# Attention's first unit beside the last key chunk of a transformer block

## The chip, the cores and the metric

The kernel runs on one NeuronCore of a Trainium2 chip. The metric is the device time of one execution, in microseconds (us). A kernel's time is the median of its runs. A profile records one execution, instruction by instruction.

The engines run their own instruction queues in order and meet through semaphores: TensorE (PE: products and transposes), VectorE (DVE), ScalarE (ACT), GpSimd (POOL) and SyncE (SP, which issues most transfers). TensorE writes its results to PSUM, eight banks of 128 x 512 floats; everything else works on SBUF, the memory on the chip.

## The reference

One block on 1024 tokens of width 1024 in float32. The part that matters here is the mixer, in three branches whose outputs are normalized, joined and projected:

```python
h = rms_norm(x, g_pre_mix[l])
proj = h @ w_in[l]
u_ssm, qkv_dsa, qkv_fox, f_logit = jnp.split(proj, offsets, axis=-1)
y_ssm = s5_mixer(u_ssm, ...)              # a state recurrence with a gate: g * sigmoid(g @ w_glu + b_glu)
y_dsa = dilated_attention(q * scale, k, v)      # 6 heads of 64
y_fox = forgetting_attention(q * scale, k, v, log_f)   # 6 heads of 64
mixed = jnp.concatenate([rms_norm(y_ssm, ...), rms_norm(y_dsa, ...), rms_norm(y_fox, ...)], axis=-1)
x = x + rms_norm(mixed @ w_out[l], g_post_mix[l])
```

Behind it stands a feed-forward part, `silu(gate) * up` and its down projection. It isn't touched.

## The kernel before

Products are made from float32 operands split in a high part (rounded to the type TensorE reads) and a low part (the rest): high by high, high by low and low by high. So each operand needs a copy on ScalarE for the high part and a subtraction on VectorE or GpSimd for the low one.

**Query and key chunks.** The queries and keys of all heads are made in 12 chunks of 128 output columns (`C_FFN` is 12); chunk `c` has kind `c % 4` (queries and keys of the dilated attention, then those of the forgetting one) and holds a pair of heads. TensorE makes a chunk as two halves of 24 products of 128x512 (`chunk_products`, lines 512 to 514), even chunks into PSUM banks 0 and 1, odd ones into banks 2 and 3. VectorE scales a half out of its bank (`evacuate_qk`, L1385; semaphore `evacuated`), ScalarE makes its high part (`qk_high_parts`, L950), GpSimd its low part (`qk_low_parts`), and SyncE stores both to a scratch in device memory (`qk_store`; semaphores `qk_out`). Between the chunks stand the steps of the state recurrence, in banks 4 to 7; its tiles lie in the same region of SBUF in which attention's tiles come later.

**Attention.** For head `i` and kind `j` (0 dilated, 1 forgetting) there are four units of 256 queries, in the order `ORDER = (3, 0, 2, 1)`. I call one `(i, j)` a half head: four units. GpSimd first loads the half head's queries and keys back from the scratch, five transfers (`stage`, L1934, semaphore `staged`). A unit goes: TensorE's scores (`scores`, L2208 to L2211) for two rows of queries, into two PSUM banks each; VectorE adds the bias and takes the row maximum (`row_max`, L1491); ScalarE takes the exponential (`exp_row`, L1006, into `pr`); TensorE transposes the result in pieces (`transposed`, L2227, into bank 4 or 5); ScalarE and VectorE split a piece in high and low part (`pt_high`, `pt_low`); TensorE multiplies by the values (`outputs`); VectorE writes the scaled rows into `ya` (`y_unit`). In the steady state the scores run two units ahead of the outputs (`bodies`). The first two units' scores, maxima and exponentials and the first two pieces stand ahead of it.

Attention begins behind the last chunk. TensorE waits for all chunks to be out of their banks and for `att_ready`, which VectorE raises twice, when it has scaled the recurrence's rows and when it has cleared the lower half of the tile `ql`. VectorE waits for all stores of queries and keys before it goes on with the third unit, because `ya` lies where their tiles lay. These are the lines on VectorE:

```python
            for g in ORDER[:2]:
                for r in range(QB):
                    row_max(0, 0, g, r)
            values_high(0, 0)
            for n in range(2):
                pt_low(0, *PIECES[n])

            for j in range(2):
                dve.wait_ge(qk_out[j], 2 * 16 * NH)
            bodies(dve, dve_unit)
```

The functions that the change touches, and what calls them:

## Time and profile before

| | us |
|---|---|
| median of 3 runs | 1245.16 |
| lowest and highest run | 1244.22, 1251.18 |
| span of the profiled execution, first to last instruction | 1245.6 |
| TensorE busy | 1199.0 |
| VectorE busy | 820.4 |
| ScalarE busy | 518.9 |
| GpSimd busy | 431.0 |

The profile gives no time for its execution besides the span. Times in rows are microseconds from the span's start unless marked ns. An engine's share counts the time in which an instruction of it ran, not how well it ran. PEld is TensorE's loading of weights, beside PE. The granted clock of TensorE is given as a share of full speed: 1.00 is 2.4 GHz, 0.50 is 1.2 GHz. In the chain of waits each piece was released by the one above it, or followed it on its engine; "issue" is time in which an engine waited for nothing that the profile shows. Line numbers in rows are those of the kernel before.

### The profile page before, as it was taken

What the parts mean: (1) busy time and instruction counts of PE and PEld (TensorE: products, weight loads), DVE (VectorE), ACT (ScalarE), POOL (GpSimd) and SP (SyncE); (2) the same over time, 40 slices, a digit from 0 to 9 for tenths busy, and PEclk for the clock granted to TensorE, in tenths of its full rate; (3) what the DMA queues carried; (4) which work ended last, traced back from release to release, by engine and by line L of the source; (5) the groups of instructions that cost most, each with busy time, mean ns of one, the idle gap of its engine ahead of it and who ended that gap; (6) DMA issues with size and microseconds to landing.
All of it is one profiled execution on the core that took longest, in us unless ns stands there. A gap on an engine that the chain in (4) does not pass through costs nothing.

```text
span 1245.6 us, 18792 instructions
## 1 busy us (share of the span) xinstructions
PE 1199.0 (96%) x6336; PEld 1016.8 (82%) x6336; DVE 820.4 (66%) x1379; ACT 518.9 (42%) x975; POOL 431.0 (35%) x392
## 2 busy tenths in 40 slices
PE   7999999989999998999999999999999999999996
PEld 6998888878888886888788888888878888888875
DVE  5524473267888886575686888866588758555585
ACT  6513111247777774344242333332233336433531
POOL 0089331143555630000624686766464400000000
PEclk9999999999999998999999999999999999999998
DMA  9242343276566522123312566563643249955641
GB/s 347 86 102 84 137 109 114 102 208 188 137 151 152 118 61 68 51 80 124 110 68 93 211 228 236 187 234 129 225 152 126 93 151 349 337 198 182 213 149 68
DMA packets 82391, 191.72 MB, mean 154 GB/s; under 512 B 21478, under 2 KB 21526, under 8 KB 81164
## 3 DMA queue, kind: packets, MB, share of 16 engines
q1 hardware_dynamic: 70220, 148.06, 34.3%
q0 software_dynamic: 11824, 42.04, 12.8%
q10 hardware_dynamic: 288, 0.85, 0.2%
q8 instruction: 35, 0.57, 0.2%
q14 instruction: 24, 0.20, 0.1%
HBM read 133.41 MB, written 56.91 MB: 153 GB/s over the span
## 4 chain that ended last, share of the span: by engine, by line
PE 85%; DVE 6%; ACT 3%; issue 3%; DMA 3%; SPq 0%; DVEq 0%; POOL 0%; ACTq 0%
PE ps L2373 9%; PE ps L2374 9%; PE ps L2375 9%; PE ps L2318 7%; PE ps L2392 5%; PE ps L2394 5%; PE ps L2393 5%; PE ps L512 4%; PE ps L514 4%; PE ps L513 3%; PE ps L2227 3%; PE ps L2346 2%; PE ps L2348 2%; PE ps L2347 2%; PE ps L2208 2%
## 5 line engine op out<-in xcount | busy, mean ns | idle before, releaser
L2392 PE MATMUL ps<-dn_hi 128*128 128x512 f32 x308 | 121.0, 393 | 1.8 <-DVE dn_lo L1223 1.7
L2393 PE MATMUL ps<-dn_lo,dn_hi 128*128 128x512 f32 x308 | 120.5, 391 | 0.0
L2394 PE MATMUL ps<-dn_hi,dn_lo 128*128 128x512 f32 x308 | 120.4, 391 | 0.0
L2373 PE MATMUL ps<-t_hi,s_hi 128*128 128x512 f32 x304 | 118.4, 390 | 0.5 <-DVE s_lo L1223 0.5
L2374 PE MATMUL ps<-t_lo,s_hi 128*128 128x512 f32 x304 | 118.3, 389 | 0.0
L2375 PE MATMUL ps<-t_hi,s_lo 128*128 128x512 f32 x304 | 118.3, 389 | 0.0
L1157 ACT ACTIVATE dn_hi<-rw 128x1024 fp32r<-128x1024 f32 x77 | 81.1, 1059 | 86.3 <-DMA rw<-wd_scratch 34.0
L1223 DVE TENSOR_TENSOR ev<-ps,ev 128x512 f32<-128x512 f32 x133 | 89.3, 683 | 41.2 <-PE ps L2375 41.0
L1223 DVE TENSOR_TENSOR dn_lo<-rw,dn_hi 128x1024 fp32r<-128x1024 f32 x77 | 91.8, 1219 | 26.2 <-ACT dn_hi L1157 25.4
L1223 DVE TENSOR_TENSOR ptl<-ps,pth 128x512 fp32r<-128x512 f32 (+1 forms) x120 | 76.2, 636 | 26.0 <-ACT pth L1016 24.5
L1122 ACT ACTIVATE s_hi<-s_sum 128x512 fp32r<-128x512 f32 x72 | 44.5, 628 | 116.3 <-PE ps L2375 66.7
L2373 PE MATMUL ps<-op_hi,s_hi 128*128 128x512 f32 x228 | 88.9, 390 | 1.5 <-DVE s_lo L1223 1.5
L2374 PE MATMUL ps<-ol,s_hi 128*128 128x512 f32 x228 | 88.8, 389 | 0.0
L2375 PE MATMUL ps<-op_hi,s_lo 128*128 128x512 f32 x228 | 88.8, 389 | 0.0
L1006 ACT ACTIVATE pr<-ps,nm 128x896 f32<-128x896 f32 (+3 forms) x96 | 71.1, 741 | 32.9 <-DVE nm L1491 32.1
L1223 DVE TENSOR_TENSOR s_lo<-s_sum,s_hi 128x512 fp32r<-128x512 f32 x72 | 63.3, 879 | 31.0 <-ACT s_hi L1122 30.9
L1825 POOL TENSOR_TENSOR op_f<-op_f 128x512 f32<-128x512 f32 x48 | 76.1, 1595 | 11.9 <-DMA op_f<-w_down 10.0
L2227 PE MATMUL ps<-ident,pr 128*128 128x128 f32 x432 | 74.3, 283 | 4.0 <-ACT pr L1006 3.1
L512 PE MATMUL ps<-op_hi,w_hi 128*128 128x512 f32 x192 | 75.3, 392 | 1.6 <-DVE fz L1369 1.6
L514 PE MATMUL ps<-op_hi,w_lo 128*128 128x512 f32 x192 | 74.8, 389 | 0.0
L513 PE MATMUL ps<-op_lo,w_hi 128*128 128x512 f32 x192 | 74.7, 389 | 0.0
L1016 ACT ACTIVATE pth<-ps 128x512 fp32r<-128x512 f32 (+1 forms) x120 | 66.1, 552 | 16.1 <-PE ps L2227 14.6
(306 smaller groups left out, 3102.2 us busy)
## 6 DMA issues: line engine op xcount, KB each, us to landing
rw<-hid_scratch SPq DMA_DIRECT2D x77, 256.0 KB, 3.8
op_f<-w_down POOLq DMA_DIRECT2D x11, 1024.0 KB, 6.9
wd_scratch<-op_f POOLq DMA_DIRECT2D x11, 1024.0 KB, 4.6
rw<-wd_scratch SPq DMA_DIRECT2D x44, 256.0 KB, 4.7
hid_scratch<-ol_f SPq DMA_DIRECT2D x10, 1024.0 KB, 5.1
w_raw<-w_stream SPq DMA_DIRECT2D x18, 512.0 KB, 4.0
raw_b<-w_stream SPq DMA_DIRECT2D x18, 512.0 KB, 6.3
rw<-w_down SPq DMA_DIRECT2D x33, 256.0 KB, 4.4
```

Of the source, the lines that this page charges most:

```text
L512: e.matmul(out, w_hi[:, j, k, :], x_hi[:, k, half(h)], start=k == 0, stop=False)
L513: e.matmul(out, w_hi[:, j, k, :], x_lo[:, k, half(h)], start=False, stop=False)
L514: last = e.matmul(out, w_lo[:, j, k, :], x_hi[:, k, half(h)], start=False, stop=k == nk - 1)
L1223: return dve.tensor_tensor(out, a, b, op)
L2227: last = pe.transpose(ps[:, 4 + slot % 2, n * P:(n + 1) * P], probs(g, r)[:, (2 * b + a) * P:(2 * b + a + 1) * P], ident[:])
L2318: last = pe.matmul(ps[:, 2 * (m % 2) + h, :], x[:, k, tok(m)], w[:, k, half(h)], start=first, stop=final)
L2373: pe.matmul(out, s_hi[:, j, k], x_hi[:, k, :], start=k == 0, stop=False)
L2374: pe.matmul(out, s_hi[:, j, k], x_lo[:, k, :], start=False, stop=False)
L2375: last = pe.matmul(out, s_lo[:, j, k], x_hi[:, k, :], start=False, stop=k == 3)
L2392: pe.matmul(out, a_hi, b_hi, start=k == 0, stop=False)
L2393: pe.matmul(out, a_hi, b_lo, start=False, stop=False)
L2394: return pe.matmul(out, a_lo, b_hi, start=False, stop=k == KH - 1)
```

## The change

The first unit (head 0, dilated, `ORDER[0]`, which is unit 3 with 7 and 8 blocks of 128 keys) is taken out of the opening that stands behind the chunks. Its scores now stand ahead of chunk 11, in banks 4 to 7 instead of 0 to 3, and its first two transposed pieces stand inside chunk 11's second half. Its exponentials go to a tile of their own, `pr_first`, over the dead tile `hs` of the recurrence. So that its bias table `lnc` can be loaded earlier, that tile changes its place and its load is issued at the recurrence's sum. GpSimd's `stage(0, 0)` waits for that sum too, instead of the squares of the gated rows. The clearing of `ql` moves up behind the sum with a semaphore of its own, and the scaling of the recurrence's rows (`ssm_scaled`) moves behind the first unit's maxima. ScalarE's copy of the last chunk's high part comes between the first unit and the second. VectorE's wait for all stores moves from the end of the opening to the first write of `ya`. A preload of ScalarE's function table is dropped.

```diff
@@ -247,8 +247,8 @@
-                     ("vs", [P, 2, NT, P], f32r), ("pth", [P, 4, 2 * QB * P], f32r),
-                     ("ptl", [P, 4, 2 * QB * P], f32r), ("vv", [P, 2, NT, DH], f32), ("lnc", [P, LNC_W], f32)],
+                     ("lnc", [P, LNC_W], f32), ("vs", [P, 2, NT, P], f32r), ("pth", [P, 4, 2 * QB * P], f32r),
+                     ("ptl", [P, 4, 2 * QB * P], f32r), ("vv", [P, 2, NT, DH], f32)],
...
+                    [("pr_first", [P, (2 * NT - 1) * P], f32)],
...
-        def score_banks(r):
-
-            return ps[:, 2 * r:2 * r + 2, :].rearrange("p b n -> p (b n)")
+        def score_banks(r, first):
+
+            at = 2 * r + (4 if first else 0)
+            return ps[:, at:at + 2, :].rearrange("p b n -> p (b n)")
...
             act.wait_ge(s5_dve, S5_DVE["y_sum"] + 1)
+            act.dma_start(lnc[:], lnc_dram).then_inc(lnc_in, 16)
             act.activation(yn[:], yn[:], ACT.Gelu_apprx_tanh).then_inc(s5_act, 1)
...
-            act.dma_start(lnc[:], lnc_dram).then_inc(lnc_in, 16)
             act.dma_start(vv[:, 0, :, :], v_dram[0]).then_inc(values_in[0], 16)
             rsqrt_act(act, nm_norm, ssy[:, 2, 0:NT], ssy[:, 1, 0:NT])
             qk_high_parts(10, 0)
-            qk_high_parts(11, 1)
...
-            act.preload_act_table_set("natural_log_exp_and_others")
-            for g in ORDER[:2]:
-                for r in range(QB):
-                    exp_row(0, 0, g, r)
+            for r in range(QB):
+                exp_row(0, 0, ORDER[0], r)
             for n in range(2):
                 pt_high(0, *PIECES[n])
+            qk_high_parts(11, 1)
+            for r in range(QB):
+                exp_row(0, 0, ORDER[1], r)
...
+            dve.memset(ql[DH:P].bitcast(f32), 0.0).then_inc(ql_zero, 1)
             steps(dve, 8, 10, qk_step, peel=2)
...
-            tt(yn[:], yn[:], ssy[:, 2, 0:NT].unsqueeze(2).to_broadcast((P, TS, SSM_W)),
-               ALU.mult).then_inc(att_ready, 1)
-            dve.memset(ql[DH:P].bitcast(f32), 0.0).then_inc(att_ready, 1)
-            evacuate_qk(11, 5, 1)
+
+            def ssm_scaled():
+
+                tt(yn[:], yn[:], ssy[:, 2, 0:NT].unsqueeze(2).to_broadcast((P, TS, SSM_W)),
+                   ALU.mult).then_inc(att_ready, 1)
...
+                if is_first(i, j, g):
+                    for n in range(2):
+                        dve.wait_ge(qk_out[n], 2 * 16 * NH)
                 dve.wait_ge(yt_mm, u + 1)
...
-            for g in ORDER[:2]:
-                for r in range(QB):
-                    row_max(0, 0, g, r)
+            for r in range(QB):
+                row_max(0, 0, ORDER[0], r)
             values_high(0, 0)
+            ssm_scaled()
             for n in range(2):
                 pt_low(0, *PIECES[n])
-
-            for j in range(2):
-                dve.wait_ge(qk_out[j], 2 * 16 * NH)
+            evacuate_qk(11, 5, 1)
+            for r in range(QB):
+                row_max(0, 0, ORDER[1], r)
             bodies(dve, dve_unit)
...
-            pool.wait_ge(s5_act, S5_ACT["y_ssm_sq"] + 1)
-            for j in range(2):
-                stage(0, j)
-                qk_low_parts(10 + j, j)
+            pool.wait_ge(s5_dve, S5_DVE["y_sum"] + 1)
+            stage(0, 0)
+            qk_low_parts(10, 0)
+            stage(0, 1)
             values_low(0, 0)
+            qk_low_parts(11, 1)
...
-            steps(pe, 10, 12, qk_step)
-
-
-            pe.wait_ge(s5_dve, S5_DVE["glu_sum"] + 1)
-            pe.wait_ge(evacuated, 2 * C_FFN)
+            qk_step(10, 5, 0, 10)
...
-            pe.wait_ge(att_ready, 2)
-            for g in ORDER[:2]:
-                for r in range(QB):
-                    scores(0, 0, g, r)
-            for n in range(2):
-                transposed(0, *PIECES[n])
+            pe.wait_ge(ql_zero, 1)
+            pe.wait_ge(s5_dve, S5_DVE["glu_sum"] + 1)
+            for r in range(QB):
+                scores(0, 0, ORDER[0], r)
+
+            def first_transposed(h, k):
+
+                if h == 1 and k in (KT // 4, KT // 2):
+                    transposed(0, *PIECES[k // (KT // 4) - 1])
+
+            chunk_products(pe, C_FFN - 1, 1, op_hi, op_lo, before=first_transposed)
+            pe.wait_ge(evacuated, 2 * C_FFN)
+            for r in range(QB):
+                scores(0, 0, ORDER[1], r)
             bodies(pe, pe_unit)
...
+            pe.wait_ge(att_ready, 1)
             for n in range(EARLY):
                 ssm_transposed(n)
```

On TensorE, the place is the end of the last chunk in the kernel before. `qa`, `ql` and `ks` are the staged queries (high and low part) and keys, `op_hi` and `op_lo` the normalized input, `w_hi` and `w_lo` the chunk's weights; in brackets stand the semaphores that a row waits for.

```order
L514 MATMUL ps<-op_hi,w_lo 128x512
L457 REGISTER_ALU
L457 COMPARE_AND_BRANCH
L2208 MATMUL ps<-ks,qa 128x512 [waits att_ready,staged0,evacuated,s5_dve]
L2209 MATMUL ps<-ks,ql 128x512
L2208 MATMUL ps<-ks,qa 128x384
L2209 MATMUL ps<-ks,ql 128x384
```

The same place of TensorE in the changed kernel, between chunks 10 and 11:

```order
L515 MATMUL ps<-op_hi,w_lo 128x512
L2220 MATMUL ps<-ks,qa 128x512 [waits staged0,s5_dve,ql_zero]
L2221 MATMUL ps<-ks,ql 128x512
L2220 MATMUL ps<-ks,qa 128x384
L2221 MATMUL ps<-ks,ql 128x384
...
L513 MATMUL ps<-op_hi,w_hi 128x512 [waits evacuated,w_split]
L514 MATMUL ps<-op_lo,w_hi 128x512
L515 MATMUL ps<-op_hi,w_lo 128x512
```

The first scores have moved ahead of the 48 products of chunk 11, and their wait for the first staging (`staged0`) with them.

On GpSimd, the place is the first staging in the kernel before; the first row is the low part of chunk 9.

```order
L1825 TENSOR_TENSOR qk_lo<-qko,qk_hi 128x1024 [waits qk_high]
L1934 DMA qa<-qk_scratch 64x1024 [waits s5_act,qk_out1,qk_out0]
L1934 DMA qa<-qk_scratch 64x1024
L1934 DMA ks<-qk_scratch 64x1024 x2
L1934 DMA ql<-qk_scratch 64x1024
```

The same place of GpSimd in the changed kernel:

```order
L1840 TENSOR_TENSOR qk_lo<-qko,qk_hi 128x1024 [waits qk_high]
L1949 DMA qa<-qk_scratch 64x1024 [waits s5_dve,qk_out1,qk_out0]
L1949 DMA qa<-qk_scratch 64x1024
L1949 DMA ks<-qk_scratch 64x1024 x2
L1949 DMA ql<-qk_scratch 64x1024
```

The staging keeps its place behind the low part of chunk 9; only the semaphore of its first transfer is another.

On VectorE, the place is the wait for all stores in the kernel before (`qk_out0`, `qk_out1`), at the third unit's first maximum; `ps` with `nm` is a row maximum.

```order
L1491 ISA ps,nm<-ps,lnc 128x256 [waits qk_done,lnc_in]
L1491 ISA nm 128x1
L1476 CAST vs<-vv 128x8x64 [waits values_in0]
L1223 TENSOR_TENSOR ptl<-ps,pth 128x512 [waits pt_high_done] x2
L1491 ISA ps,nm<-ps,lnc 128x640 [waits lnc_in,qk_done,qk_out0,qk_out1]
```

The same wait of VectorE in the changed kernel, at the first write of `ya`:

```order
L1503 ISA ps,nm<-ps,lnc 128x512 [waits qk_done,lnc_in]
L1503 ISA nm 128x1
L1232 TENSOR_TENSOR ya<-ps,rden 128x2x64 [waits yt_mm,rden_done,qk_out1,qk_out0]
L1517 RECIPROCAL rden<-den 128x2 [waits exp_done]
L1503 ISA ps,nm<-ps,fb 128x896 [waits lnc_in,qk_done,fb_in]
```

The wait has moved from the third unit's first maximum to the first unit's rows, behind the maxima of all four units of the first half head.

## Rows read from the trace of the kernel before

**Rows 1.** The page's first part: busy us, share of the span, instructions.

```profile
PE 1199.0 (96%) x6336; PEld 1016.8 (82%) x6336; DVE 820.4 (66%) x1379; ACT 518.9 (42%) x975; POOL 431.0 (35%) x392
```

**Rows 2.** Busy time by stretch: length, each engine, granted clock, DMA share, GB/s.

```profile
261.60:272.60 11.00, 11.00 (x49) 8.79 (x47) 6.19 (x9) 2.65 (x4) 9.31 (x11) 1.00 1.13 299
272.60:278.90 6.30, 2.98 (x13) 2.26 (x13) 3.39 (x7) 5.00 (x8) 2.37 (x1) 0.89 1.27 269
278.90:284.30 5.40, 5.40 (x24) 5.11 (x23) 2.99 (x8) 2.20 (x6) 2.17 (x2) 0.50 1.02 410
```

**Rows 3.** Chain that ended last, at attention's start: start, us, what.

```profile
272.64 0.70 DVE qko L1385
273.37 1.07 ACT qk_hi L950
274.51 2.38 POOL qk_lo L1825
276.91 6.30 DMA qk_scratch<-qk_lo
283.37 0.83 DVE ps L1491
```

**Rows 4.** Timeline of TensorE: start, us, line, output<-inputs, form, idle before.

```profile
261.56 0.39 PE L512 MATMUL ps<-op_hi,w_hi 128*128 128x512 f32 x1
...
272.22 0.39 PE L514 MATMUL ps<-op_hi,w_lo 128*128 128x512 f32 x1
273.44 0.47 PE L2208 MATMUL ps<-ks,qa 128*128 128x512 f32 x1 [0.83 <-issue]
...
275.03 0.39 PE L2209 MATMUL ps<-ks,ql 128*128 128x512 f32 x1
...
278.94 1.91 PE L2227 MATMUL ps<-ident,pr 128*128 128x128 f32 x8
280.50 0.78 PE L2208 MATMUL ps<-ks,qa 128*128 128x512 f32 x1
...
298.84 0.48 PE L2208 MATMUL ps<-ks,qa 128*128 128x512 f32 x1
...
315.57 0.48 PE L2208 MATMUL ps<-ks,qa 128*128 128x512 f32 x1
```

**Rows 5.** Timeline of GpSimd: first staging, and one with little beside it.

```profile
257.06 2.61 POOL L1825 TENSOR_TENSOR qk_lo<-qko,qk_hi 128x1024 fp32r<-128x1024 f32 x1 [19.13 <-ACT qk_hi L950]
261.38 1.07 POOL L1934 DMA_DIRECT2D qa<-qk_scratch  x2 [1.72 <-ACT mb L986]
...
263.42 0.57 POOL L1934 DMA_DIRECT2D ql<-qk_scratch  x1
...
342.85 1.10 POOL L1934 DMA_DIRECT2D qa<-qk_scratch  x2
...
344.92 0.57 POOL L1934 DMA_DIRECT2D ql<-qk_scratch  x1
```

**Rows 6.** Tile `ql`, from issue to landing: issues at 263.42, then 344.92.

```profile
DMA to landing us min/median/max: 8.2/8.2/8.2
...
DMA to landing us min/median/max: 5.8/5.8/5.8
```

**Rows 7.** Two later stretches at half clock, columns as in rows 2.

```profile
486.87:492.50 5.63, 5.63 (x13) 4.43 (x14) 4.10 (x6) 0.00 (x0) 0.00 (x0) 0.50 0.03 11
...
1209.30:1212.70 3.40, 3.40 (x8) 2.73 (x9) 3.00 (x5) 2.83 (x9) 0.00 (x0) 0.50 0.00 0
```

**Rows 8.** Timeline of VectorE: second unit's maximum, first write of `ya`.

```profile
277.72 0.30 DVE L1491 CUSTOM_DVE_ANT_0 ps<-ps,lnc 128x128 f32<-128x128 f32 x1 [0.67 <-PE ps L2209]
...
291.32 0.29 DVE L1223 TENSOR_TENSOR ya<-ps,rden 128x128 f32<-128x128 f32 x1
```

**Rows 9.** Timeline of ScalarE: end of the first unit's exponentials, second unit's first.

```profile
278.10 0.19 ACT L1006 ACTIVATION_READ_ACCUMULATOR pr<-ps,nm 128x1 f32 x1
278.19 0.36 ACT L1006 ACTIVATE pr<-ps,nm 128x128 f32<-128x128 f32 x1
278.44 0.20 ACT L1006 ACTIVATION_READ_ACCUMULATOR pr<-ps,nm 128x1 f32 x1
```

More of the change, by code:

```diff
@@ L171, in block_kernel @@
                              "pt_high_done", "pt_low_done"))
-        pv_done, ot_done, yt_mm, rden_done, y_done, att_ready = (sem(n) for n in (
-            "pv_done", "ot_done", "yt_mm", "rden_done", "y_done", "att_ready"))
+        pv_done, ot_done, yt_mm, rden_done, y_done, att_ready, ql_zero = (sem(n) for n in (
+            "pv_done", "ot_done", "yt_mm", "rden_done", "y_done", "att_ready", "ql_zero"))
         y_att_sq, tile_scaled, mix_mm, mix_high, mix_split = (sem(n) for n in (
@@ L287, in block_kernel @@
              "z"))
-        t1_raw, t4_raw = r3["t1_raw"], r3["t4_raw"]
+        t1_raw, t4_raw, pr_first = r3["t1_raw"], r3["t4_raw"], r3["pr_first"]
         r4 = region("chunk_region", 24 * KB + 4 * TS * (SSM_W + NH) + 64,
@@ L842, in width, with is_first, probs @@
             return (QB * g + r + 1) * P
-        def probs(g, r):
+        def is_first(i, j, g):
+            return isinstance(i, int) and i == 0 and j == 0 and g == ORDER[0]
+        def probs(g, r, first):
             q_ = QB * g + r
+            if first:
+                return pr_first[:, r * (NT - 1) * P:r * (NT - 1) * P + width(g, r)]
             at = P * q_ * (q_ + 1) // 2
@@ L1005, in exp_row @@
                 act.wait_ge(row_max_done, u * 2 + (r + 1))
-                act.activation(probs(g, r), score_banks(r)[:, 0:width(g, r)], ACT.Exp, scale=-1.0,
+                first = is_first(i, j, g)
+                act.activation(probs(g, r, first), score_banks(r, first)[:, 0:width(g, r)], ACT.Exp, scale=-1.0,
                                bias=nm[:, g, r:r + 1], accum_out=den[:, g, r:r + 1]).then_inc(exp_done, 1)
@@ L1490, in row_max @@
                 dve.sem_inc(dve_waited, 1)
-                dve.tensor_tensor_reduce(out=score_banks(r)[:, 0:w], in0=score_banks(r)[:, 0:w], in1=bias,
+                scored = score_banks(r, is_first(i, j, g))[:, 0:w]
+                dve.tensor_tensor_reduce(out=scored, in0=scored, in1=bias,
                                          scale=-1.0, scalar=3e38, op0=ALU.add, op1=ALU.min,
@@ L2186, in _ @@
             last.then_inc(s5_pe, 1)
-            steps(pe, 10, 12, qk_step)
-            pe.wait_ge(s5_dve, S5_DVE["glu_sum"] + 1)
-            pe.wait_ge(evacuated, 2 * C_FFN)
+            qk_step(10, 5, 0, 10)
             def scores(i, j, g, r):
-                u, w = unit(i, j, g), width(g, r)
+                u, w, first = unit(i, j, g), width(g, r), 4 if is_first(i, j, g) else 0
                 if g == ORDER[0] and r == 0:
@@ L2205, in scores @@
                     n = min(HALF, w - b * HALF)
-                    out, key = ps[:, 2 * r + b, 0:n], slice(b * HALF, b * HALF + n)
+                    out, key = ps[:, first + 2 * r + b, 0:n], slice(b * HALF, b * HALF + n)
                     masked = j == 1 and b == (w - 1) // HALF
@@ L2227, in transposed @@
                     last = pe.transpose(ps[:, 4 + slot % 2, n * P:(n + 1) * P],
-                                        probs(g, r)[:, (2 * b + a) * P:(2 * b + a + 1) * P], ident[:])
+                                        probs(g, r, is_first(i, j, g))[:, (2 * b + a) * P:(2 * b + a + 1) * P],
+                                        ident[:])
                 last.then_inc(pt_mm, 1)
```

## Prediction

> **What bounds the kernel now.** I read the page's first part, then busy time by stage around the change, then the chain of waits there, then the timelines of TensorE and of GpSimd. TensorE is busy for 96% of the span [rows 1], so what the change can save lies where TensorE idles or runs slowly. That is one place: chunk 11 of the query and key projections (the last key chunk) is dense, the next 6.3 us hold only 2.98 us of TensorE work, and the 5.4 us after that are full but at a granted clock of 0.50 [rows 2]. The chain of waits names what stands behind it: the copy out of the last chunk, its high part, its low part, then the store of the low part, 6.30 us long, and only then the row maximum of the third attention unit at 283.37 us [rows 3]. On TensorE's timeline the last chunk starts at 261.56 and its last product at 272.22, so 48 products take 0.227 us each; the first unit's scores start at 273.44 and the third unit's at 280.50 [rows 4]. The same scores stand at 298.84 and 315.57 in the next two half heads (one head of one attention kind): the first half head takes 18.34 us, the next 16.73. The opening therefore costs 7.9 us from the end of the chunk (272.6) to the third unit's scores, and 1.6 us more in the first half head.
>
> **The change, part by part.** What is taken off the stretch behind the chunk is the first unit's scores (1.8 us, 273.44 to the step after 275.03) and eight transposes (278.94 to 280.50 at half clock, 1.56 us; about 0.8 us at full clock, an estimate) [rows 4]. They are not saved: they run ahead of and inside chunk 11. Saved are the waits between them.
>
> *When the first scores can start.* This is the term that decides. TensorE works in order, and the first scores now stand ahead of chunk 11, with a wait for the five staging transfers of queries and keys. Before, those transfers had the whole of chunk 11 to land. GpSimd issues them behind the low part of chunk 9, which runs from 257.06 for 2.61 us; the wait that is relaxed (from the squares to the recurrence's sum) removes only GpSimd's idle 1.72 us, so the first issue moves from 261.38 to 259.7 [rows 5]. The last of the five was issued at 263.42 and landed 8.2 us later [rows 6]: 10.2 us after the first issue. A staging with little beside it, at 342.85 to 344.92 with 5.8 us to landing, takes 7.9 [rows 5, 6]. Those are the bounds. The bias table's load leaves this stretch, the store of chunk 9's low part enters it, and one load of values stays; so the traffic is nearer the first case, and I take 9.5. The scores then start at 269.2 (267.6 to 269.9), while chunk 10 ends at 261.6: TensorE, and chunk 11 behind the waiting scores, stand still for 7.6 us.
>
> *Until the chunk ends.* Scores 1.8, chunk 48 x 0.227 = 10.9, transposes 0.8, the tail of the last product 0.2: 13.7 us at full clock, to 282.9. The first transposes stand 30 products, 6.8 us, behind the scores. Before, the first unit's second exponential was read out at 278.29, 3.0 us behind the end of its scores [rows 4, 9], so the maxima and exponentials are covered by 3.8 us; if they were not, the transposes would wait and each microsecond would count. VectorE's scaling of the recurrence's rows (moved behind the first maxima) and the memset of the query tile's lower half (moved under chunk 8) lie in idle time of VectorE.
>
> *The clock.* An idle stretch like this one is followed by slow products. The dense stretch from 486.87 stayed at 0.50 for 5.63 us, the one at 1209.30 for 3.40 us with 8 products, 0.425 us each, against 0.227 [rows 7]. So 0.47 of each slow microsecond is lost. I take 4.8 us of it, since the wait here is longer than the one before 1209 and the work behind it denser than that at 487: 2.2 us (1.6 to 2.6). The chunk then ends at 285.1. The Trainium skill, "TensorE: Matmul & The Clock Gate", section "HAM oscillation — how this bites in real kernels", speaks against a change of this kind: an array that waits for data is throttled, and each new burst begins at half rate. It prices the loss at half of the throttled time, 2.4 us here, an estimate by that page; the sum would be 0.2 us longer. The trace agrees on the two levels; that this particular gap triggers it no run has shown yet.
>
> *Behind the chunk.* The last chunk's second half leaves its bank in 0.8 us, as before (272.6 to 273.44). The second unit's scores follow, but ScalarE first makes the last chunk's high part, 1.07 us [rows 3], then the exponential, which took 0.45 us with its accumulator read (278.19 to 278.64) [rows 9]. VectorE's row maximum of 0.30 us [rows 8] fits beside that copy. The third unit's scores wait for this exponential: 0.8 + 1.1 + 0.5 + 0.1 = 2.5 us after the end, at 287.6 against 280.50, so 7.1 us later. From there the first half head should run as the second, without half clock and without the store wait: 1.6 us come back [rows 4]. The sum is 7.1 - 1.6 = 5.5 us.
>
> *The store wait.* It moves to the first rows of output, whose write stands at 291.32 [rows 8]. In the new order that is some 9.2 us behind the third unit's scores, 11.7 us behind the chunk's end; the store lands 10.6 us behind it (276.91 + 6.30 against 272.6) [rows 3]. It is covered by 1.1 us; later landings would hold VectorE's queue, with the following maxima behind it, one for one. The skipped preload of ScalarE's function table and the third GpSimd low part, which now comes behind the values' low part, cost nothing: both lie under TensorE's products, and the low part needs the end of the chunk anyway.
>
> The profile's span is 1245.6 us, 0.4 us above the median of the runs, 1245.16; the page names nothing outside the span. Attention and all behind it follow TensorE, so the shift stays: 1245.16 + 5.5 = 1250.7 us.
>
> **The rivals.**
> - *The staging lands early.* If the five transfers were there when chunk 10 ends, the gap and the slow products go, and 7.6 + 2.2 us with them: 5.5 - 9.8 = -4.3, 1240.9 us. It decides at a landing of 263.7 with the slow clock, 265.9 without: 4 to 6.2 us behind the first issue. The lone staging's 7.9 and GpSimd's place in line, both in rows, speak against it. 0.06.
> - *A short gap.* The lone landing, 7.9 us, and the 3.40 us slow stretch: 5.5 - 1.6 - 0.6 = 3.3, 1248.5 us. For it speaks that the bias table is out of the way; against it the key stores. 0.18.
> - *The clock falls a second time.* Behind the chunk TensorE idles for about 1.9 of 2.5 us, and in the trace of before it idled 3.3 of 6.3 us and fell [rows 2]. Another 3.40 us stretch at 0.47 is 1.6 us: 7.1, 1252.3 us. With the late landing and nothing won back in the first half head it is 5.5 + 0.7 + 0.4 + 1.6 + 1.6 = 9.8, 1255.0 us. 0.20 together.
>
> **How the numbers follow.** The forecast has 0.56, spread from about 1249 to 1253. About 0.5% (6.2 us) is what a measurement here tells from no change, and the forecast lies just inside it: of its 0.56 I put 0.34 inside and 0.22 beyond. With the short gap inside, and 0.18 of the second fall's 0.20 beyond, that gives faster 0.06, same 0.54, slower 0.40. The range of 1247.3 to 1254.2 leaves out the early landing, half the tails of the forecast and the worst of the second fall, under 0.2 in all.
>
> **What would show it.** In the changed kernel: a gap on TensorE's timeline ahead of the first scores, from about 261.6 to 269, released by the staging; a granted clock near 0.5 at the head of chunk 11; no wait of VectorE for a store of keys; the third unit's scores near 287.6 and the same scores of the next half head near 304.3 (298.84 before). If the first scores stand directly behind chunk 10, the decisive term is wrong and the kernel is faster. If the gap is there and the end comes no later, then the opening of attention was costlier than I read it, or a later stage has slack that takes the delay up.

## The result and the profile after

The changed kernel's median is 1252.84 us (1250.08 to 1262.11, 9 runs), that of the kernel before 1244.22 us (1242.36 to 1251.18, 9 runs). The ratio is 1.0058, with a 95% interval of 1.0037 to 1.0080: slower by about 7 us, 4.6 to 10. The time is inside the predicted range, 1247.3 to 1254.2, and 2.1 us above the predicted 1250.7; the ratio lies a little beyond the 0.5% that the prediction took for the bound between the same and slower. Ratios leave out runs over 1.5% above the fastest of the same kernel, which are two of the ten runs of the kernel with 22 added products below, its profiled one among them.

The profiled execution of the changed kernel has a span of 1248.7 us. First, busy time by stretch (the columns are the stretch, its length, each engine's busy time with its instructions, TensorE's granted clock, the share of the DMA engines and their GB/s), for the stretch that [rows 2] show of before:

```profile
261.60:270.10 8.50, 0.14 (x1) 0.01 (x1) 1.44 (x6) 2.27 (x4) 5.53 (x8) 0.67 1.18 259
270.10:273.40 3.30, 3.28 (x8) 2.78 (x9) 1.16 (x2) 0.08 (x1) 0.00 (x0) 0.50 1.10 367
273.40:274.60 1.20, 1.20 (x4) 0.95 (x3) 0.72 (x1) 1.02 (x2) 0.00 (x0) 0.50 1.49 280
274.60:286.00 11.40, 11.40 (x54) 9.08 (x53) 5.03 (x7) 2.40 (x4) 3.26 (x1) 1.00 0.33 56
286.00:288.40 2.40, 0.78 (x6) 0.54 (x5) 1.47 (x5) 1.59 (x4) 0.47 (x1) 1.00 0.00 0
```

TensorE does nothing for 8.4 us, then works for 4.5 us at a granted clock of 0.50 (the lower of its two levels, 1.2 GHz), then is dense at full clock to the end of the chunk. Its timeline names the waits and answers to [rows 4]:

```profile
261.35 0.39 PE L515 MATMUL ps<-op_hi,w_lo 128*128 128x512 f32 x1
270.12 0.77 PE L2220 MATMUL ps<-ks,qa 128*128 128x512 f32 x1 [8.38 <-DMA ql<-qk_scratch]
273.45 0.63 PE L513 MATMUL ps<-op_hi,w_hi 128*128 128x512 f32 x1
...
286.82 0.33 PE L2220 MATMUL ps<-ks,qa 128*128 128x128 f32 x1 [0.78 <-DVE qko L1394]
...
288.38 0.50 PE L2220 MATMUL ps<-ks,qa 128*128 128x512 f32 x1 [0.84 <-ACT pr L1014]
...
290.06 0.40 PE L2220 MATMUL ps<-ks,qa 128*128 128x512 f32 x1
...
305.01 0.48 PE L2220 MATMUL ps<-ks,qa 128*128 128x512 f32 x1
```

The first scores wait 8.38 us for the last staged tile. The third unit's scores stand at 288.38 (280.50 before), the same scores of the next half head at 305.01 (298.84 before): 7.9 us late, then 6.2. GpSimd's timeline answers to [rows 5]:

```profile
257.06 2.61 POOL L1840 TENSOR_TENSOR qk_lo<-qko,qk_hi 128x1024 fp32r<-128x1024 f32 x1 [17.46 <-ACT qk_hi L958]
259.62 1.07 POOL L1949 DMA_DIRECT2D qa<-qk_scratch  x2
...
261.67 0.56 POOL L1949 DMA_DIRECT2D ql<-qk_scratch  x1
```

The row of its last transfer in the view of transfers (KB each, us from issue to landing) answers to [rows 6]:

```profile
ql<-qk_scratch POOLq DMA_DIRECT2D x1, 256.0 KB, 8.3
```

So it landed at 270.0. The staging goes out as soon as GpSimd has made the low part of chunk 9. GpSimd had stood idle for 17.46 us ahead of it, because that low part waits for ScalarE and the staging is written behind it.

To follow the 6.2 us to the end, I cut each execution at the first of the 304 products of one form in the feed-forward part (high part of tokens by high part of weights). The row of that form in the view of its tile gives the first and the last start. Of the kernel before:

```profile
L2373 PEld LDWEIGHTS ps<-t_hi,s_hi x304: 186/188/188, 658.5 to 1016.8; 128*128 128x128 f32 x152
```

Of the changed kernel:

```profile
L2395 PEld LDWEIGHTS ps<-t_hi,s_hi x304: 186/188/188, 663.8 to 1021.8; 128*128 128x128 f32 x152
```

At 658.5 and 663.8 the changed kernel is still 5.3 us late. The 304 products take 358.3 and 358.0 us. From the first of them to the end of the span it is 587.1 us before and 584.9 in the changed kernel: in the profile before, the clock fell once more near 1209 [rows 7], and in the profile after it did not. So the two spans differ by 3.1 us only, while the medians differ by 8.6. The runs of both kernels lie about 1.6 us above their own span: the profiled execution of before is one of the longer ones (1247.2, an estimate from its span of 1245.6, against a median of 1244.22), that of the changed kernel one of the shorter (1250.32 against 1252.84).

### The profile page after: what moved, and what is told of

Same layout as the page of the kernel before. It is cut to its first block, busy times and chain, and to the rows that moved or that the text cites. A ratio compares the mean times of both kernels' runs of the same rounds, so it can differ in the third digit from the quotient of the medians.

```text
span 1248.7 us, 18789 instructions
## 1 busy us (share of the span) xinstructions
PE 1196.3 (96%) x6336; PEld 1013.7 (81%) x6336; DVE 821.4 (66%) x1379; ACT 518.9 (42%) x974; POOL 431.5 (35%) x392
## 4 chain that ended last, share of the span: by engine, by line
PE 57%; issue 14%; POOL 11%; DMA 7%; DVE 6%; ACT 3%; POOLq 0%; SPq 0%; DVEq 0%; ACTq 0%
PE ps L2339 7%; POOL op_f L1840 6%; PE ps L2414 5%; PE ps L2416 5%; PE ps L2415 5%; POOL s_sum L1840 4%; DMA wd_scratch<-op_f 3%; PE ps L2395 3%; PE ps L2397 3%; PE ps L2396 3%; PE ps L2239 3%; PE ps L2220 2%; PE ps L2368 2%; PE ps L2370 2%; PE ps L2369 2%
## 5 line engine op out<-in xcount | busy, mean ns | idle before, releaser
L1014 ACT ACTIVATE pr<-ps,nm 128x128 f32<-128x128 f32 (+3 forms) x94 | 69.2, 736 | 30.7 <-DVE nm L1503 29.8
L1840 POOL TENSOR_TENSOR op_f<-op_f 128x512 f32<-128x512 f32 x48 | 76.4, 1601 | 11.4 <-DMA op_f<-w_down 9.5
L2239 PE MATMUL ps<-ident,pr 128*128 128x128 f32 x417 | 70.8, 279 | 4.0 <-ACT pr L1014 3.1
```

Source lines behind the costliest of these rows:

```text
L1840: return pool.tensor_tensor(out, a, b, op)
L2239: last = pe.transpose(ps[:, 4 + slot % 2, n * P:(n + 1) * P], probs(g, r, is_first(i, j, g))[:, (2 * b + a) * P:(2 * b + a + 1) * P], iden ...
```

## The experiments

All ratios are to the kernel before on the same chip, with a 95% interval. "Third unit" is the start of the third unit's scores (280.50 before, 288.38 in the changed kernel), "next half head" that of the same scores there (298.84, 305.01). The loop of added products and the two repeats at the end ran on another chip than the eight kernels ahead of them. The theory is that the opening lost the wait for the staging, one for one, and beside it a part to the clock.

### Staging ahead of the low part of chunk 9

```diff
-            qk_low_parts(9, 1)
...
             stage(0, 0)
+            qk_low_parts(9, 1)
             qk_low_parts(10, 0)
```

> The changed kernel with one thing moved: GpSimd issues the first staging ahead of the low part of chunk 9 instead of behind it. Theory (the staging lands too late, and TensorE stands still and then runs slowly): the five transfers are issued from about 238, when the low part of chunk 8 is done, and land by 249, before chunk 10 ends at 261.6; the gap of 8.4 us and the half clock at the head of chunk 11 (worth some 2 us) both go. The third unit's scores then start near 277.9 (288.4 in the changed kernel, 280.5 before), and the median lies about 4 us below that of before, some 10.5 us below the changed kernel. Rival A (the interleaving itself costs: scores and transposes among the products of chunk 11, VectorE and ScalarE in another order): the gap goes, but chunk 11 takes longer than 13.7 us with what stands in it, or the transposes wait, and the time stays at or above that of before. Rival B (a later stage took the delay up, so that the gap is not what the time is made of): the time moves by less than half of 10 us against the changed kernel.

Measured: 1241.37 us, ratio 0.9957 (0.9928 to 0.9985). On GpSimd's timeline the staging now starts 20 us earlier:

```profile
239.27 1.07 POOL L1948 DMA_DIRECT2D qa<-qk_scratch  x2
```

On TensorE's timeline:

```profile
261.03 0.39 PE L515 MATMUL ps<-op_hi,w_lo 128*128 128x512 f32 x1
261.26 0.39 PE L2220 MATMUL ps<-ks,qa 128*128 128x512 f32 x1
...
262.98 0.39 PE L513 MATMUL ps<-op_hi,w_hi 128*128 128x512 f32 x1
...
277.31 0.50 PE L2220 MATMUL ps<-ks,qa 128*128 128x512 f32 x1 [0.84 <-ACT pr L1014]
```

The staging's data and its tiles were ready 20 us earlier; only its place in GpSimd's order held it. With it moved, the scores stand directly behind chunk 10 at full clock and take 1.72 us, where they took 3.33 in the changed kernel (270.12 to 273.45). The five loads themselves were no quicker: the last landed 11.4 us after the first issue, at 250.7. The third unit comes 11.1 us earlier than in the changed kernel and 3.2 earlier than before. The theory holds.

### The store wait alone

```diff
                 u = unit(i, j, g)
+                if isinstance(i, int) and i == 0 and j == 0 and g == ORDER[0]:
+                    for n in range(2):
+                        dve.wait_ge(qk_out[n], 2 * 16 * NH)
                 dve.wait_ge(yt_mm, u + 1)
...
-            for j in range(2):
-                dve.wait_ge(qk_out[j], 2 * 16 * NH)
             bodies(dve, dve_unit)
```

> The kernel before with one part of the change alone: VectorE waits for all stores of queries and keys at the first write of its output rows instead of ahead of the third unit's maximum. Theory: VectorE's 1.1 us idle for the store at 283.4 goes and the wait is covered at its new place (no idle there); the first half head shortens by 1.1 us at most, less where TensorE at half clock is what ends last there, so the time is 0.5 to 1.1 us below before, which is not to be told from no change. Rival: the store is late at the new place too, and VectorE's queue holds the third unit's write and what stands behind it: the time rises by up to 2 us.

Measured: 1244.93 us, ratio 0.9989 (0.9964 to 1.0015), no difference. Its profile's row of the third unit's scores on TensorE's timeline:

```profile
279.07 0.47 PE L2209 MATMUL ps<-ks,qa 128*128 128x512 f32 x1
```

It stands 1.4 us earlier than in the profile before, and the product takes 0.47 us where it took 0.78 [rows 4]: the clock did not fall in the opening of this execution. Of the 1.4 us, 0.4 are the earlier end of chunk 11. These scores stand ahead of the wait that was moved, so the rest is a difference between two executions and not the edit's work. What the store wait of before cost is too little to be seen in the time.

### The first scores between the halves of chunk 11

```diff
-            for r in range(QB):
-                scores(0, 0, ORDER[0], r)
...
-                if h == 1 and k in (KT // 4, KT // 2):
-                    transposed(0, *PIECES[k // (KT // 4) - 1])
+                if h == 1 and k == 0:
+                    for r in range(QB):
+                        scores(0, 0, ORDER[0], r)
+                if h == 1 and k in (KT - 2, KT - 1):
+                    transposed(0, *PIECES[k - (KT - 2)])
```

> The changed kernel with the first unit's scores between the two halves of chunk 11 instead of ahead of both, and its two transposed pieces ahead of the last two steps of the second half. Theory: the staging still lands near 270.0; the first half of chunk 11 (5.45 us) runs in what was the gap, so TensorE stands still from 267.1 to 270.0 only, and the clock falls less or not at all. Behind 270.0: scores 1.8, second half 5.45, transposes 0.8, so the chunk ends near 278.3 at full clock and up to 1.6 us later with a slow stretch, the third unit's scores start near 281 to 282.5, and with the 1.6 us won back in the first half head the time is 1 us below to 0.5 us above before. Rival (each microsecond of the gap is not worth one at the end, or the interleaving costs): the time stays more than 3 us above before.

Measured: 1246.79 us, ratio 1.0000 (0.9977 to 1.0023). TensorE's waits on its timeline:

```profile
269.73 0.77 PE L2220 MATMUL ps<-ks,qa 128*128 128x512 f32 x1 [2.92 <-DMA ql<-qk_scratch]
281.37 0.33 PE L2220 MATMUL ps<-ks,qa 128*128 128x128 f32 x1 [1.91 <-DVE qko L1394]
282.93 0.80 PE L2220 MATMUL ps<-ks,qa 128*128 128x512 f32 x1 [0.84 <-ACT pr L1014]
```

Half of the chunk, 5.4 us, fills most of the wait, and 2.92 us stay. The third unit comes 5.4 us earlier than in the changed kernel, and the slowdown is gone: the landing hardly moved, what TensorE had to do meanwhile decides. A wait of 2.92 us is still followed by products of half speed (0.77 us). The third unit is 0.4 us behind the expected 281 to 282.5, and the clock fell once more there (0.80 us).

### Four of the five loads early

`stage` gets two more arguments here, the first and the last of its five loads that it issues:

```diff
-            qk_low_parts(9, 1)
...
-            stage(0, 0)
+            stage(0, 0, 0, 4)
+            qk_low_parts(9, 1)
+            stage(0, 0, 4, 5)
             qk_low_parts(10, 0)
```

> The early staging, but with the fifth of its loads, ql, left behind the low part of chunk 9 as in the changed kernel. The other four are then long in place and ql goes out alone at about 259.4. Bounds of its landing from rows: 4.1 us (the median of a load of 256 KB of another kind in the feed-forward part) to 8.3 us (ql as the last of five), so 263.5 to 267.7, and TensorE waits 1.7 to 6.0 us behind chunk 10 at 261.8 instead of 8.4 or none. Theory, each us of that wait is a us later in the opening, and the fall of the clock comes on top only if it falls: third unit's scores at 277.3 + 1.7 to 6.0 = 279.0 to 283.3 at full clock, 2 more if it falls; time 1.7 to 6 us above the kernel with the whole staging early, 1243 to 1247.5. Rival, the wait is free up to some length because VectorE and ScalarE set the pace of the opening: third unit's scores within 0.5 of 277.3 and the same time as with all five early.

Measured: 1247.37 us, ratio 1.0006 (0.9975 to 1.0036). TensorE's timeline:

```profile
264.37 0.47 PE L2221 MATMUL ps<-ks,qa 128*128 128x512 f32 x1 [2.79 <-DMA ql<-qk_scratch]
...
282.15 0.50 PE L2221 MATMUL ps<-ks,qa 128*128 128x512 f32 x1 [0.84 <-ACT pr L1014]
```

The busy time by stretch behind the wait:

```profile
264.40:265.40 1.00, 1.00 (x5) 0.91 (x6) 0.00 (x0) 0.00 (x0) 1.00 (x1) 1.00 0.74 303
265.40:268.70 3.30, 3.30 (x10) 2.59 (x9) 2.79 (x6) 1.40 (x3) 3.30 (x6) 0.54 0.65 201
```

The load alone lands 4.8 us behind its issue, against 8.3 as the last of five. TensorE waits 2.79 us, the scores begin at full clock, and the clock falls somewhat over 1 us into the work. The third unit is 4.84 us later than with the whole staging early: 0.2 us for the later end of chunk 10 in this execution, 2.9 from there to the first score (the profile counts 2.79 of it as idle), and 1.7 from the scores to the third unit (17.78 us against 16.05), which the clock cost. So the wait is not free, and short as it is, it did not leave the clock up. The rival (VectorE and ScalarE set the pace) is out.

### The wait filled with products that nobody reads

```diff
             pe.wait_ge(s5_dve, S5_DVE["glu_sum"] + 1)
+            for n in range(36):
+                pe.matmul(ps[:, 7, :], op_hi[:, n % KT, 0:P], op_hi[:, n % KT, half(0)], start=True, stop=True)
             for r in range(QB):
                 scores(0, 0, ORDER[0], r)
```

> The changed kernel with 36 more products of 128x512 whose result nobody reads, in bank 7 ahead of the first scores, where TensorE stood still: 36 x 0.227 = 8.2 us of the 8.4 us gap. Theory (the slow products behind the gap are worth some 2 us by themselves): the scores still wait for the staging until about 270, but run at full clock; the third unit's scores start near 286.3 instead of 288.4, and the median is about 2 us below the changed kernel (some 4 us above before). Rival (the slow clock there costs nothing, because something else ends last): the third unit's scores stay near 288.4 and so does the time. Should the added products end behind the landing of the staging, the gain is less by that.

Measured: 1272.82 us, ratio 1.0193 (1.0152 to 1.0233). The opening did what it should, by TensorE's timeline:

```profile
261.81 8.32 PE L2285 MATMUL ps<-op_hi 128*128 128x512 f32 x36
270.20 0.50 PE L2220 MATMUL ps<-ks,qa 128*128 128x512 f32 x1
...
286.40 0.49 PE L2220 MATMUL ps<-ks,qa 128*128 128x512 f32 x1 [0.84 <-ACT pr L1014]
```

From the first scores to the third unit it takes 16.20 us at full clock and 18.26 in the changed kernel (270.12 to 288.38). The difference, 2.06 us, is what the clock's fall costs there. But the whole kernel is 20 us slower than the changed one. That comes from the feed-forward part. The form that was counted above, in the view of its tile:

```profile
L2397 PEld LDWEIGHTS ps<-t_hi,s_hi x304: 186/188/330, 664.4 to 1050.7; 128*128 128x128 f32 x152
```

TensorE's largest wait in that part (us in total, times, the longest):

```profile
PE ps L2397 <- DVE s_lo L1232: 21.1, 4, 8.1
```

The 304 products take 386.3 us instead of 358. Four waits for VectorE's low parts make up 21.1 us, and behind three of them the products began at half clock (at 847.43, 892.67 and 939.89 us; hence the row's maximum of 330 ns). In the changed kernel the same waits are short:

```profile
PE ps L2395 <- DVE s_lo L1232: 1.8, 2, 1.5
```

I had not expected this, and gave it four kernels.

The same 36 products in the kernel before, between the landing of its staged rows and its first scores:

```diff
             pe.wait_ge(att_ready, 2)
+            pe.wait_ge(staged[0], 80)
+            for n in range(36):
+                pe.matmul(ps[:, 7, :], qa[:, 0, 0:P], qa[:, 0, half(0)], start=True, stop=True)
             for g in ORDER[:2]:
```

> The kernel before with 36 products of 128x512, which nobody reads, between the landing of the staged rows and the first scores; nothing of the change is in it. Theory A, the products cost only the time that they take on TensorE at full clock: 36 x 0.227 = 8.2 us, the third unit's scores at 288.7 instead of 280.50, and a time 6.5 to 8.2 us above the kernel before, since some of it may be won back in the units behind, with the feed-forward part as long as before (GpSimd waits 41 to 42 us there for its stores of weight sums). Theory B, it is the 36 added instructions of TensorE that made the feed-forward part of the run with the filled gap slow: 25 us or more on top of that, over 1270 us.

And in the kernel with the early staging, at the place shown first:

> The early staging with the same 36 products ahead of the first scores, which here wait for nothing: TensorE stays at full clock and starts the scores 8.2 us later, at 269.4 to 270.1. Theory, a delay of the opening is paid one to one: third unit's scores at 277.31 + 8.2 = 285.5, and a time 8 us above the kernel with the staging early, about 1249.5; with the delay of 8.4 us by waiting, in the changed kernel, the clock's fall comes on top. If 36 added instructions of TensorE make the feed-forward part slow, 1270 or more.

Measured: 1273.41 us, ratio 1.0228 (1.0172 to 1.0285), and 1274.03 us, ratio 1.0239 (1.0193 to 1.0285). The openings are late by about the products alone: third unit at 288.98 (280.50 + 8.5), and at 286.38 (277.31 + 9.1, where chunk 10 ends 0.9 later in this execution). TensorE's timeline of the first of the two:

```profile
273.74 8.44 PE L2272 MATMUL ps<-qa 128*128 128x512 f32 x36 [0.83 <-issue]
...
288.98 0.78 PE L2208 MATMUL ps<-ks,qa 128*128 128x512 f32 x1
```

Both feed-forward parts are slow again (382.4 and 381.3 us for the 304 products). So it has nothing to do with the change. Then 22 instead of 36 products, in the changed kernel:

> The changed kernel with 22 instead of 36 such products ahead of its first scores: 22 x 0.227 = 5.0 us of the 8.4 us of waiting are filled, 3.4 us stay idle right before the scores. If a wait that short leaves the clock at full speed, the scores start at 270.1 as in the changed kernel but take 1.8 instead of 3.3 us, chunk 11 is at full speed and the third unit's scores come at 286.4 as with 36 products (288.38 in the changed kernel); if the clock falls all the same, they come at 288.4. Time by the opening alone: about 2 us under the changed kernel in the first case, equal to it in the second. If added instructions of TensorE make the feed-forward part slow, as the run with 36 can be read, the time is about 20 us above the changed kernel again; if that was something of that one kernel, it is not.

Measured: 1258.28 us (1248.80 to 1267.93, 10 runs), ratio 1.0076 (1.0047 to 1.0106) by eight of them, whose median is 1256.27 us. The profiled execution is one of the two long ones, with a fall of the clock already between 150 and 200 us, so only its opening is read, and nothing rests on it alone. On TensorE's timeline:

```profile
276.12 0.79 PE L2220 MATMUL ps<-ks,qa 128*128 128x512 f32 x1 [3.23 <-DMA ql<-qk_scratch]
...
295.10 0.50 PE L2220 MATMUL ps<-ks,qa 128*128 128x512 f32 x1 [0.84 <-ACT pr L1014]
```

With 3.23 us of wait left, the clock fell as after 8.4: from the scores to the third unit it is 18.98 us. The first case that was expected, a short wait that leaves the clock up, is wrong here, as it is after 2.92 and 2.79 us in the runs above. The 20 us of the kernel with 36 products did not come with 22. The last of the four has the 36 products as a loop of 12 turns over three:

```diff
+            with pe.Fori(0, 12):
+                for n in range(3):
+                    pe.matmul(ps[:, 7, :], op_hi[:, n, 0:P], op_hi[:, n, half(0)], start=True, stop=True)
```

> The changed kernel with the same 36 products ahead of its first scores, now written as a loop of 12 turns over three products, so that TensorE's program grows by a few instructions instead of 72. Opening as in the unrolled form: scores at about 270.2 at full clock, third unit's scores at 286.4 (288.38 in the changed kernel). Theory, the slow feed-forward part of the unrolled form comes from the added instructions ahead of it and not from the products' work: here GpSimd waits 41 to 42 us for its stores of weight sums as in the kernel before, and the time is that of the changed kernel less the clock's part of the opening, 2 to 2.5 us, 1249 to 1251 where the changed kernel has 1251 to 1253 on the same chip. Rival, it is the work (or the heat of it): the time is over 1268 again.

Measured: 1257.18 us (1255.22 to 1259.24), ratio 1.0108 (1.0092 to 1.0123). The third unit is at 285.91 with the products starting 0.45 us earlier, so the opening repeats up to there. The 304 products take 365.9 us, 7.6 more than in the kernel before. Neither theory came out: the loop form is not free of the slow part, and it is far from as slow as the unrolled one. But the unrolled ones ran on another chip, and on the loop's own chip the early staging took 366.3 us without any added product (next section). So what the loop adds, and what unrolling does, is not shown.

### The early staging and the changed kernel again, on one chip

> The early staging once more, unaltered, beside the changed kernel itself on one chip. Theory: 3 to 5 us under the kernel before (0.9957 in the first run) and 9 to 11 us under the changed kernel, which are the wait of 8.4 us and the clock's 2 to 2.5 us, in the profile third unit's scores at 277.3. Rival, the gain in the first run was one of that chip and its clock: within 2 us of the kernel before.

> The changed kernel, unaltered, on the same chip as the two runs beside it. Expected: 1.004 to 1.008 of the kernel before as in its first result, third unit's scores between 288.0 and 288.6, the clock at half in the first scores again. If the half clock there came by chance, as the late half-clock stretches of the end do, it is missing here and the third unit's scores come near 286.

Measured: early staging 1243.28 us (1240.16 to 1249.17, 12 runs), ratio 0.9998 (0.9981 to 1.0016); changed kernel 1255.65 us (1250.89 to 1259.38, 6 runs), ratio 1.0086 (1.0067 to 1.0105). They differ by 12.4 us, a little more than expected. But the early staging is not faster than the kernel before this time. Its opening repeats (third unit 277.84), and its profile shows what took the gain. The form counted above, in the view of its tile:

```profile
L2395 PEld LDWEIGHTS ps<-t_hi,s_hi x304: 186/188/330, 654.3 to 1020.6; 128*128 128x128 f32 x152
```

GpSimd's timeline there:

```profile
799.58 6.48 POOL L1840 TENSOR_TENSOR op_f<-op_f 128x512 f32<-128x512 f32 x4 [3.06 <-DMA op_f<-w_down]
...
843.67 6.82 POOL L1840 TENSOR_TENSOR op_f<-op_f 128x512 f32<-128x512 f32 x4 [4.40 <-DMA op_f<-w_down]
```

The very same kernel reached this part at 653.9 in the first run and at 654.3 here; its 304 products took 358.3 us then and 366.3 now. GpSimd loads down weights, adds them and stores the sums, each step behind the one before, and here some loads land later (the two waits in the rows; the second addition waited 3.11 us in the first run). In the first run the addition that now starts at 799.58 started at 795.78 and waited for nothing. TensorE waited 7.4 us here for VectorE's low parts, which stand behind GpSimd's sums (2.0 in the first run). Of the 12 runs, five lie between 1248.3 and 1249.2 and seven between 1240.2 and 1243.7, which looks like two outcomes, as in this profile and the first.

The changed kernel's second profile has its first scores late and at half clock again, on TensorE's timeline:

```profile
271.81 0.76 PE L2220 MATMUL ps<-ks,qa 128*128 128x512 f32 x1 [8.50 <-DMA ql<-qk_scratch]
...
290.42 0.59 PE L2220 MATMUL ps<-ks,qa 128*128 128x512 f32 x1 [0.84 <-ACT pr L1014]
...
293.29 0.63 PE L2220 MATMUL ps<-ks,qa 128*128 128x512 f32 x1
...
308.62 0.47 PE L2220 MATMUL ps<-ks,qa 128*128 128x512 f32 x1
```

Here the clock fell a second time behind the chunk: from the third unit to the next half head it is 18.20 us, against 16.63 in the first profile (the product at 293.29 took 0.63 us, the same one at 290.06 there 0.40). The third unit is 1.8 us behind the expected 288.0 to 288.6, because chunk 10 itself ended 1.6 us later in this execution, behind a fall of the clock between 161 and 165 us. The ratio is a little beyond the expected 1.004 to 1.008.

### The profiles side by side

Start of the third unit's scores, of the next half head's, of the feed-forward products that the rows above count, then from there to the end of the span, in us (the profile with 22 products is left out):

```
                        third unit  next half head  feed-forward  from there to the end
before                      280.50          298.84         658.5                  587.1
changed                     288.38          305.01         663.8                  584.9
changed, again              290.42          308.62         668.2                  586.4
store wait alone            279.07          296.96         657.2                  587.0
scores between halves       282.93          301.14         660.7                  585.8
four loads early            282.15          300.34         660.2                  586.9
staging early               277.31          293.95         653.9                  587.0
staging early, again        277.84          294.47         654.3                  593.1
wait filled, 36             286.40          304.59         664.4                  613.4
wait filled, loop           285.91          302.54         661.6                  593.0
before and 36               288.98          306.21         665.3                  609.8
staging early and 36        286.38          304.59         664.2                  608.3
```

Between the second and third columns lie 358.8 to 360.2 us in every kernel: what the opening loses or gains is still there at the feed-forward part. What differs behind that is no work of the opening.

Between the first and the second column lie 16.63 or 16.64 us in four profiles of the changed order (changed, staging early twice, loop) and 18.19 to 18.21 us in the other five. In these five the clock fell a second time, at the third unit's scores or just behind them, at a cost of 1.6 us. The changed kernel itself is found on both sides.

## Why the prediction came out as it did

**The gap.** Right in kind and 0.8 us too small. I took 9.5 us from the first issue to the landing; it took 10.4 (259.62 to 270.0), beyond the upper bound of 10.2 from the kernel before, although the bias table's load had left the stretch. The gap is 8.4 us, not 7.6. That it is the cause is shown: with the staging early it is gone, and so are 11.1 us of delay.

**The clock.** 2.2 us predicted (1.6 to 2.6). The filled wait gives 2.06; the second profile of the changed kernel, from its scores to the third unit, 18.61 against 16.20 us, gives 2.4. The slow part was about 4.5 us, near the 4.8 taken. That was in part luck: 4.8 is a value between 3.40 and 5.63 us, and one of the two reasons for it, work denser than at 487, is not in [rows 7], where that stretch is busy throughout (5.63 of 5.63 us). The eight score products took 3.33 us where they take 1.72 at full clock: 0.48 of the slow time was lost. This is what the Trainium skill, "TensorE: Matmul & The Clock Gate", section "HAM oscillation — how this bites in real kernels", tells of an array that waits for data: it starts again at half rate, and half of the throttled time is lost. The changed kernel's trace agrees on both; with four loads early it differs on the start, where the first product took 0.47 us at full clock and the fall came over 1 us later.

**Behind the chunk.** 2.5 us predicted from the chunk's end to the third unit, measured 2.5 (285.87, the end of the last product at full speed, to 288.38). The third unit is at 288.38 instead of 287.6, all of it the gap. 1.6 us were to come back in the first half head and 1.7 did: 305.01 against the predicted 304.3, 6.2 us late where the sum said 5.5.

**The store wait.** It cost nothing, as predicted, with more cover than the 1.1 us: the key stores went out at 287.88 and 290.33 and took 2.6 and 3.0 us, where the store in [rows 3] took 6.30, and the first output rows were written at 297.51. Moving the wait alone changed no time.

**From the sum to the time.** Here the prediction was weakest. The page's "names nothing outside the span" was right of the page, but 1.6 us do lie outside it, so the profile before was not 0.4 but 3 us above a typical run. Only the difference was used, but it starts from 280.50, and the opening of that one execution holds a fall of the clock that the profile with the store wait alone has not; there the third unit came 1.0 us sooner behind the chunk. How typical runs of the kernel before open is not shown. What the sum left out is the second fall of the clock, which I had as a rival with 0.20 and 1.6 us. It was absent in the first profile of the changed kernel and there in the second, where it cost 1.6 us (18.20 less 16.63), and there in five of the nine profiles of the changed order: 0.20 was too little. Where it comes, the 1.6 us that the first half head was to give back do not come back. The measured 7 us, with an interval of 4.6 to 10, agrees with 6.2 us where it is absent and 7.8 where it is there; how often it comes in runs without a profile is not known. The line of 0.5% that the prediction drew fell between the forecast and the result: 0.8 us in the landing and a rival that came in part.

**The other rivals.** The early landing, priced at 1240.9 us, was wrong for the change as it stands, but the kernel with the staging early shows its terms: priced at 9.8 us less, the third unit would be at 277.8, and it came at 277.31 and 277.84. Its times were 1241.37 us on one chip and 1243.28 on the other, so that the first lies so near 1240.9 is in part luck. The short gap did not come. Its price for the clock, 1.6 us for a stretch of 3.40, is about what the run with a wait of 2.79 us lost (1.7).

## What to carry to other kernels

When a unit of work is moved ahead of another on an engine that works in order, its inputs must be early too: here the scores moved 11 us forward on TensorE and their staging 1.8 us on GpSimd. Look at what stands ahead of the issuing instruction on the queue that issues the loads; here GpSimd idled 17 us in front of a subtraction that had nothing to do with the staging, and swapping two calls took off 11 to 12 us. A wait of a few microseconds in the middle of dense products cost its length here and about 2 us more behind it (1.7 after 2.79 us, 2.1 and 2.4 after 8.4 and 8.5).

## What the runs showed of the hardware that was not expected

- The feed-forward part has several outcomes: its 304 products of one form took 358 to 359 us in seven profiles, 366 in three (one of them of a kernel that had 358 on another chip), and 381 to 386 in three with 36 unrolled products added far ahead of it. In the longer ones GpSimd waited longer for its loads of down weights (14 to 15 and 22 to 23 us in all, against 9.5 to 11), and TensorE for low parts (7 to 8 and 16 to 21 us, against 2 to 3). Why added products at 262 to 274 us, or nothing at all, bring on the slow outcomes stays open. Whether unrolling matters is not shown either, since the loop ran on another chip.
- Because of it, whether the early staging beats the kernel before is not settled (0.9957 once, 0.9998 once), though it reaches the feed-forward part 4.2 and 4.6 us ahead of the profile before (2.9 and 3.3 ahead of the one with the store wait alone).
- A wait of 2.79 us was enough for the clock to fall, and it fell over 1 us after the work had begun again, not at its start. The same kernel can show a fall in one execution and not in another.
